# A depthwise convolution on VectorE in place of diagonal-matrix matmuls

## The edit

The 62 diagonal matmuls of a block become 62 VectorE operations that accumulate in SBUF (`cacc`). The convolution joins the side list, so that it is put in ahead of the next block's projections, and `lnpull` takes five operations at a time instead of one. The tile `uT` gets one dependency record for each block, and `diagw` is gone.

```diff
+                R_uTb = [Res("uTb%d" % i) for i in range(len(blocks) + 1)]
+                cacc, R_cacc = mk(st, "cacc", (128, 2, 512), F32)
...
-                diagw, R_diagw = mk(st, "diagw", (128, 2, CW, 128), BF16)
...
-                for hf in range(2):
-                    for j in range(CW):
-                        P.dve(lambda e, hf=hf, j=j: e.tensor_scalar(out=diagw[:, hf, j, :], in0=ident[:],
-                                                                    scalar1=cwT[:, hf, j:j + 1], scalar2=None, op0=ALU.mult),
-                              reads=[R_ident, R_cwT], writes=[R_diagw])
...
-                def lnpull(n=1):
+                def lnpull(n=5):
...
                     lnpull(1000)
+                    P.side_begin()
+                    for j in range(CW):
+                        for hf in range(2):
+                            src = uT[:, hf, t0 + j + 2:t0 + j + 2 + W]
+                            if j == 0:
+                                P.dve(lambda e, hf=hf, src=src: e.tensor_scalar(out=cacc[:, hf, 0:W], in0=src, scalar1=cwT[:, hf, 0:1], scalar2=None,
+                                                                                op0=ALU.mult),
+                                      reads=[R_uTb[b], R_uTb[b + 1], R_cwT], writes=[R_cacc])
+                            else:
+                                P.dve(lambda e, hf=hf, src=src, j=j: e.scalar_tensor_tensor(out=cacc[:, hf, 0:W], in0=src, scalar=cwT[:, hf, j:j + 1],
+                                                                                            in1=cacc[:, hf, 0:W], op0=ALU.mult, op1=ALU.add),
+                                      reads=[R_uTb[b], R_uTb[b + 1], R_cwT, R_cacc], writes=[R_cacc])
                     for hf in range(2):
-                        bank = 2 + hf
-                        for j in range(CW):
-                            P.pe(lambda e, hf=hf, j=j, bank=bank: e.matmul(psb[bank][:, 0:W], lhsT=diagw[:, hf, j, :],
-                                                                           rhs=uT[:, hf, t0 + j + 2:t0 + j + 2 + W],
-                                                                           start=(j == 0), stop=(j == CW - 1)),
-                                 reads=[R_diagw, R_uT], writes=[R_ps[bank]])
...
+                        P.act(lambda e, hf=hf: e.activation(out=ycv[:, hf, 0:W], in_=cacc[:, hf, 0:W], func=AF.Identity, bias=cvp[:, hf, 0:1]),
+                              reads=[R_cacc, R_cvp], writes=[R_ycv])
+                        P.act(lambda e, hf=hf: e.activation(out=ysq[:, hf, 0:W], in_=cacc[:, hf, 0:W], func=AF.Square, bias=cvp[:, hf, 0:1]),
+                              reads=[R_cacc, R_cvp], writes=[R_ysq])
...
-                    P.side_begin()
```

More of the change, by code:

```diff
@@ L371, in build @@
                 P.dve(lambda e: e.memset(onesf[:], 1.0 / 256.0), writes=[R_onesf])
-                P.dve(lambda e: e.memset(uT[:, :, 0:32], 0.0), writes=[R_uT])
+                P.dve(lambda e: e.memset(uT[:, :, 0:32], 0.0), writes=[R_uTb[0]])
                 P.dma("sp", cwl[:], prm["conv_w"][l], writes=[R_cwl])
@@ L444, in main @@
                         P.dve(lambda e, hf=hf: e.tensor_tensor(out=uT[:, hf, 32 + t0:32 + t0 + W], in0=psb[2][:, 0:W], in1=sg[:, 0:W], op=ALU.mult),
-                              reads=[R_ps[2], R_sg], writes=[R_uT])
+                              reads=[R_ps[2], R_sg], writes=[R_uTb[b + 1]])
                     for kind in range(2):
```

## The computation

```python
def conformer_conv(a, gate, w_dw, b_dw, ln_g, ln_b):
    u = a * jax.nn.sigmoid(gate)
    u_pad = jnp.pad(u, ((0, 0), (CONV_WIDTH - 1, 0), (0, 0)))
    y = lax.conv_general_dilated(
        u_pad, w_dw[:, None, :].astype(u.dtype), window_strides=(1,), padding="VALID",
        dimension_numbers=("NWC", "WIO", "NWC"), feature_group_count=CONV_DIM)
    y = y.astype(jnp.float32) + b_dw.astype(jnp.float32)
    mu = jnp.mean(y, axis=-1, keepdims=True)
    var = jnp.mean(jnp.square(y - mu), axis=-1, keepdims=True)
    y = (y - mu) * lax.rsqrt(var + EPS) * ln_g.astype(jnp.float32) + ln_b.astype(jnp.float32)
    return jax.nn.silu(y).astype(a.dtype)
```

## The kernel as it stood

| what | value |
|---|---|
| median time | 10,840.35 us |
| the profiled execution's own time | 10,829.2 us |
| its span on the slowest core (core 6) | 10,827.7 us |
| PE busy | 7,771.0 us (72%) |
| DVE busy | 4,319.9 us (40%) |
| ACT busy | 2,915.1 us (27%) |
| granted TensorE clock, mean of core 6 | 0.743 |
| one full block of the projection stage | 92.4 us |

### Its profile

The page is one execution under the profiler, slowest core; times in us unless marked ns, Lnnn a source line. Parts: engine busy times, 40 slices in busy tenths (PEclk is TensorE's granted clock), DMA queues, the critical chain, the costliest instruction groups (busy, mean ns, idle before and its releaser), DMA issues.

```text
span 10827.7 us, 120420 instructions; the slowest of 8 cores (10732.3 to 10827.7 us)
## 1 busy us (share of the span) xinstructions
PE 7771.0 (72%) x32096; PEld 3613.9 (33%) x32470; DVE 4319.9 (40%) x7847; ACT 2915.1 (27%) x5872; POOL 1127.5 (10%) x520
## 2 busy tenths in 40 slices
PE   0367477877766888777747678787776677777777
PEld 0133123333323333333333333333332333333334
DVE  1122127666623333333322223776662333333332
ACT  0122244444431111111112234444443111111111
POOL 1000003333310000000000000433331000000000
PEclk9988555665557888888878875665555788887778
DMA  6311540000003222222231120000000322222223
GB/s 91 66 47 44 91 67 10 11 11 11 11 24 96 84 82 82 82 82 82 82 108 47 48 44 10 10 11 11 11 11 27 94 82 82 82 82 72 65 73 110
DMA packets 657722, 605.19 MB, mean 56 GB/s; under 512 B 203810, under 2 KB 615136, under 8 KB 653392
## 3 DMA queue, kind: packets, MB, share of 16 engines
q1 hardware_dynamic: 587680, 533.46, 16.9%
q0 software_dynamic: 69376, 64.00, 4.2%
HBM read 578.02 MB, written 142.59 MB: 67 GB/s over the span
## 4 chain that ended last, share of the span: by engine, by line
PE 57%; DMA 15%; DVE 13%; issue 8%; ACT 6%; SPq 1%; DVEq 1%; ACTq 0%; POOL 0%; POOLq 0%
PE psb L1209 9%; PE psb L1232 9%; PE psb L1213 9%; PE psb L642 6%; PE psb L629 5%; PE psb L424 3%; DMA w_b<-exp_w 2%; DMA kT_d<-qkst 2%; DMA qT_d<-qkst 2%; ACT PT L636 2%; PE psb L1107 2%; PE psb L515 2%; PE psb L659 2%; DVE hn L1119 2%; PE psb L1142 2%
## 5 line engine op out<-in xcount | busy, mean ns | idle before, releaser
L636 ACT ACTIVATE PT<-psb 128x512 bf16<-128x512 f32 (+2 forms) x2832 | 1410.4, 507 | 1767.9 <-PE psb L629 1359.5
L642 PE MATMUL psb<-PT,Vt 128*65 128x512 bf16 (+2 forms) x2832 | 1376.5, 487 | 573.4 <-ACT PT L636 454.0
L629 PE MATMUL psb<-Qt,Kt 70*128 70x512 bf16 (+2 forms) x2832 | 1373.7, 497 | 46.8 <-DMA Qt<-qT_d 46.8
L1209 PE MATMUL psb<-tTb,w 128*128 128x512 bf16 (+1 forms) x4432 | 1031.7, 379 | 79.1 <-DMA w<-w_b 55.7
L1213 PE MATMUL psb<-tTb,w 128*128 128x512 bf16 (+1 forms) x4608 | 1050.8, 374 | 0.0
L1232 PE MATMUL psb<-w2all,actg 128*128 128x512 bf16 x4140 | 941.0, 388 | 34.9 <-DVE actg L1221 30.1
L1219 DVE TENSOR_TENSOR s<-s,psb 128x512 f32<-128x512 f32 (+1 forms) x576 | 370.3, 643 | 1394.9 <-PE psb L1213 1229.9
L642 PEld LDWEIGHTS psb<-PT,Vt 128*65 128x65 bf16 x2832 | 378.3, 134 | 1632.8 <-issue 1621.3
L949 POOL TENSOR_TENSOR tC<-wre,cosT 128x1024 f32<-128x1024 f32 x66 | 267.7, 4056 | 5318.2 <-ACT ot L657 3729.0
L1217 ACT ACTIVATE s<-psb 128x512 f32<-128x512 f32 (+1 forms) x576 | 323.5, 562 | 1737.0 <-PE psb L1209 1581.0
L424 PE MATMUL psb<-zT,win 128*128 128x512 bf16 (+2 forms) x2114 | 535.4, 411 | 228.6 <-ACT vst L475 65.0
(11 more groups left out here) (262 smaller groups left out, 9454.6 us busy)
## 6 DMA issues: line engine op xcount, KB each, us to landing
w<-w_b SPq DMA_DIRECT2D x288, 1024.0 KB
w_b<-exp_w POOLq DMA_DIRECT2D x96, 512.0 KB, 8.7
h_d<-hn SPq DMA_DIRECT2D x33, 512.0 KB
hbuf<-h_d SPq DMA_DIRECT2D x33, 512.0 KB
hld<-h_d SPq DMA_DIRECT2D x33, 512.0 KB
w2all<-w_b SPq DMA_DIRECT2D x32, 512.0 KB
mixT<-mixT_d SPq DMA_DIRECT2D x16, 1024.0 KB
hbuf<-x SPq DMA_DIRECT2D x31, 512.0 KB
```

What stands on the lines that cost most here:

```text
L629: P.pe(lambda e: e.matmul(psb[bank][:, 0:Wq], lhsT=K_[:, k0:k0 + 128], rhs=Q_[:, qs:qs + Wq], start=True, stop=(not diag)), reads=[R_K, R_ ...
L636: P.act(lambda e: e.activation(out=pt[:, 0:Wq], in_=psb[bank][:, 0:Wq], func=AF.Exp), reads=[R_ps[bank]], writes=[R_pt])
L642: P.pe(lambda e: e.matmul(psb[obank][0:65, qs - t0:qs - t0 + Wq], lhsT=V_[:, ki, :], rhs=pt[:, 0:Wq], start=(ki == 0), stop=(ki == nk - 1) ...
L1209: P.pe(lambda e, kc=kc, fh=fh, wt=wt, b1=b1: e.matmul(psb[b1][:, 0:W], lhsT=wt[:, kc, fh * 128:(fh + 1) * 128], rhs=tTb[:, kc, 0:W], start ...
```

## On the chip

The kernel now needs 5.4% more time.

The kernel became slower. The ratio of after to before is 1.054, with a 95% interval of 1.039 to 1.069. The medians of all executions are 11,491 us (11 runs) and 10,939 us (10 runs of before, measured beside it). In some executions one die runs at a lower granted clock; the ratio leaves those out, and the profiled execution, 11,285 us, is one of the others.

The account below looks back on a forecast made before the run. The projection stage's chain of TensorE, SyncE's stores and serial preparation was taken as bound, with VectorE pacing one stretch after the change. Twice 215 us less about 20 us gave +410 us: 11,250 us, range 11,070 to 11,400 us.

Parts of the forecast that it names:

- the convolution would set the length of the projections' stretch: Between q projections and forget gate: VectorE needs about 53 us against about 39 us of stores, some 14 us a block.
- the norm would stand exposed at the block's end: Layer norm's statistics, reciprocal and six passes fall behind the forget gate's chain with nothing overlapping, about 14 us a block.
- the next loads would stand behind the norm's stores: On SyncE's queue the next block's loads wait for the norm's stores: 5 us from issue to first use.
- the diagonals' building would be saved once: Building the diagonals is no longer needed: about 20 us less, taken off twice 215 us.
- The rival: Passes hide in the 39 us of stores; removed 13 us pay for the exposed norm; near 10,850 us; 0.13 within 2%.
- -13 - 2: Per full block: 62 diagonal matmuls removed, 13.4 us, all on the chain, and 2 us for evictions.
- the gate's exponentials that queue behind the new evictions: At the forget gate, exponentials stand behind the convolution's evictions, some 5 us a block.
- the sum's lower value (+23): Per full block: -13 - 2 + 14 + 14 + 5 + 5, about +23 to +27 us.
- -15, +180, +50: Per layer: first block gains 15 us, seven blocks lose some 180, the short last block about 50.
- The distance of the passes: Each dependent VectorE pass over 512 columns: 0.68 us plus 0.1 us idle, 0.78 us, 48 us a block.

## Review

### Why the prediction was wrong in size and right in direction

The prediction said 11,250 us, slower by 410 us, from the projection stages alone. Slower it is, and the time went where it was said to go; but the measured ratio, 1.054 (1.039 to 1.069), makes 11,427 us of the 10,840 us of before, +587 us (+427 to +745), above the 11,070 to 11,400 us that were said. The traces show +526 us in the stages in question, where +410 was said.

**The main cause of the outcome.** The 62 dependent VectorE passes of a block of 512 positions last longer than the stretch of projections into which they are queued: with them it takes 55.2 us, before it took 42.3. With the matmuls put back in the very same place in the queue, the projection stage of layer 0 (from its first token load to the attention's first load of Q, mean of eight cores) fell from 1,073 to 897 us (before the change: 804); with the passes left in place but cut to a quarter of their columns it fell to 928 us. That is 176 of the 269 us, shown; over the cores at the higher granted clock alone (0.81 and above with the matmuls back, 0.86 before) it is 187 of 279 (1,073 to 886; before 794). Of these, 97 us are the wait of each pass for the one ahead of it: with a dependency record for each half of the accumulator, and the same arithmetic, the stage took 976 us. Moving the layer norm's operations into the block after, as the kernel before had them, gave 54 us with the convolution on VectorE, and 74 us with it on TensorE (897 to 823); what the norm costs at the end of the block is thus the second cause. The last 19 us (823 to 804) lie in the last, short block and the end of the stage (on core 7: 71.8 us after the last gated input, 47.7 before); they were not split further.

**What held.** That the convolution would set the length of the projections' stretch: said 39 to 53, +14 us a block; measured 42.3 to 55.2, +12.9. Both ends were said too low, by 3.3 and 2.2 us, and the difference came out close partly by luck. That the norm would stand exposed at the block's end: said 14, measured 16.7 (576.8 to 593.6 in the timeline of after), of which some 1.6 are the lower clock in its statistics (3.52 us for four matmuls, 1.88 before; an estimate from these two rows). That the next loads would stand behind the norm's stores: said 5, measured 4.2. That the diagonals' building would be saved once: said 20, measured 21 in layer 1's set-up. The rival, that the passes hide under the stores and the time stays at 10,850, did not occur: in the block shown the first cast of k came behind 23 passes (19.57 us), not behind a store.

**The step that failed: the matmuls were credited at their full length.** The prediction put "-13 - 2" us for the removed matmuls and their evictions, and 5 us for the gate's exponentials that queue behind the new evictions. But the gate's chain, from its exponential to the eviction of the scan's input, had been running underneath the matmuls, and so had the next loads. The timeline of before, core 6:

```profile
701.88 0.69 DVE L444 TENSOR_TENSOR uT<-psb,sg 128x512 bf16<-128x512 f32 x1 [4.73 <-PE psb L424]
...
742.30 0.68 ACT L485 ACTIVATE fe<-psb,negb 8x512 f32<-8x512 f32 x1
...
744.84 13.57 PE L515 MATMUL psb<-uT,diagw 128*128 128x512 bf16 x61
...
749.73 1.03 ACT L508 CAST sust<-psb 128x512 bf16<-128x512 f32 x2
...
759.72 1.05 ACT L401 ACTIVATE junk<-hbuf 128x1024 bf16<-128x1024 f32 x1
```

The gate's first activation (742.30) came ahead of the first convolution matmul (744.84), and its last eviction (749.73, 1.03 us long) ended 8 us before the matmuls did. With them gone the evictions and the gate's chain stand bare, 12.4 us (564.55 to 576.9 in the timeline of after), where 5 was said. With the passes on VectorE and the norm moved a block later, the end of a block held nothing but the evictions, the gate's chain and the loads, and still took 18.5 us; before, with the matmuls in it, it took 14.9. So there the removed matmuls gave nothing back. The first block points the same way, since after the change no convolution and no norm stand among its projections: on core 7 it got only 4.9 us shorter in layer 0 (90.6 to 85.7) and 0.7 us in layer 1 (88.7 to 88.0), where 15 was said. The seven further blocks took +211 us, where +180 was said; of the 7.8 us by which a full block's +30.8 (92.4 to 123.2) exceeds the sum's lower value (+23), this term is 7.4.

**A second size that was off: the end of the stage.** The last block has 128 columns, but the full convolution of the block before it is queued among its projections, and then it runs its own. The prediction gave this 50 us; measured from the last gated input to the attention's first load of Q it is 121.1 us against 47.7, +73.4. The timeline of the kernel after, core 7:

```profile
1370.74 0.72 ACT L521 ACTIVATE ycv<-cacc,cvp 128x512 f32<-128x512 f32 x1 [9.19 <-DVE cacc L517]
...
1390.59 19.03 DVE L517 SCALAR_TENSOR_TENSOR cacc<-uT,cwT,cacc 128x128 f32<-128x128 bf16 x42
1410.10 8.09 DVE L517 SCALAR_TENSOR_TENSOR cacc<-uT,cwT,cacc 128x128 f32<-128x128 bf16 x18 [0.47 <-DVE cacc L517]
...
1437.19 0.42 SPq L106 DMA_DIRECT2D Qt<-qT_d  x1
```

The convolution of the block before ends at 1,370.74, its norm follows alone, and only then the 62 short passes begin: the 60 that accumulate take 27.6 us, and TensorE and ScalarE stand idle meanwhile. The prediction had the two convolutions but not the wait for the norm between them.

So in a layer -15, +180, +50 became -5, +211, +73 (core 7, layer 0): 279 us in place of 215.

The distance of the passes was said to be 0.78 us and is 0.85: 0.75 us long and 0.1 us of wait. The 0.68 us had been taken from a pass with two operands and no scalar; the trace of before had a row for the right operation as well (SCALAR_TENSOR_TENSOR, 128x512, 750 ns, in the expert stage), and it was not used. Over 62 passes that is 4.3 us; the stretch came out only 2.2 us longer than said, because a cast of k or v starts before the pass ahead of it has ended (the cast at 653.11 behind passes that run to 653.19).

### What to carry to other kernels

Work that leaves an engine is worth its length only if nothing else ran beneath it: look for the next longest chain over the same stretch, and count the difference. Before moving many small dependent operations to an idle engine, compare their spacing (length and wait) times their number with the stretch that must hide them, not with the idle share of that engine; and let independent halves have records of their own. Where work is put into a queue ahead of other work, what waits inside it holds up all that stands behind it, so a chain of short waits belongs a block later, a piece at a time.

### What the runs showed of the hardware

A VectorE pass that waits for the pass just ahead of it costs 0.85 us (19.57 us for 23), and one that waits for the pass before that 0.67 us (15.32 us for 23), for the same 512 columns: the wait costs more than its visible gap of 0.1 us, because it also takes away the overlap of two passes that follow freely. VectorE's group by form, 560 to 1,040 us, with a record for each half (core 7; busy us, mean ns, idle before):

```profile
L518 DVE SCALAR_TENSOR_TENSOR cacc<-uT,cwT,cacc 128x512 f32<-128x512 bf16 x240 | 161.2, 742 | 0.0
```

A pass still lasts 0.74 us there, but the next one starts 0.67 us after it, with no idle time between them. The Trainium skill, VectorE: DVE Perf Modes, section "The DRAIN you can't avoid", says of eight `tensor_copy` operations, with a semaphore after each or after the last alone, that "the semaphore costs nothing extra here". For these accumulating passes the runs show 0.18 us each, so the sentence doesn't carry over to them; the measurement decides.

TensorE worked at the lower of its two levels (1.2 and 2.4 GHz) more of the time after the change, in which it had less to do: over the projection stage of layer 0 (core 7) it was busy for 480 of 1,060 us after and for 532 of 780 us before, and the granted clock fell from a mean of 0.87 to 0.71. Eight projection matmuls that took 1.89 us at the upper level took 3.57 us at the lower one, after a wait of 8.72 us for VectorE's cast (653.94). With the matmuls back in the queue the mean was 0.81 on the same core. What the clock alone cost was not measured, and it changed along with the engine in every experiment. In the block shown it can be little: in the stretch of projections VectorE came last in any case, the preparation took 34.8 us (before 35.3), and of the rest the norm's statistics took 3.52 us in place of 1.88, some 1.6 of the 31 us by which a block grew.
